# Unread TensorE products in the waits of a two-layer mixture-of-experts step

**Profiler page.** One profiled execution on the slowest core, in us unless ns is written; L12 is line 12 of the kernel. 1 busy time (PEld: TensorE's weight loads), 2 busy tenths in 40 slices (PEclk: granted clock), 3 DMA queues, 4 the chain that ended last, 5 costly groups with the idle time before them and its releaser, 6 DMA issues.

```text
span 1491.9 us, 14846 instructions
## 1 busy us (share of the span) xinstructions
PE 1287.9 (86%) x5760; PEld 584.5 (39%) x5760; DVE 328.2 (22%) x1086; ACT 259.9 (17%) x569; POOL 120.1 (8%) x167
## 2 busy tenths in 40 slices
PE   7999999689988998898884998769988989889892
PEld 5756544433323332333223775433333323323230
DVE  0153225522111111111004222431111111111004
ACT  1123340121111111111113000111111111111113
POOL 3101110100000100000001000100100010000001
PEclk9999799779999999999996999769999999999996
DMA  8840534939999999999998344349999999999983
GB/s 212 220 170 21 170 99 173 415 139 421 417 421 420 420 422 420 421 420 417 422 361 303 147 169 171 137 158 373 422 421 420 421 419 421 420 420 421 420 351 100
DMA packets 94940, 474.29 MB, mean 318 GB/s; under 512 B 16147, under 2 KB 21827, under 8 KB 78484
## 3 DMA queue, kind: packets, MB, share of 16 engines
q1 hardware_dynamic: 82700, 456.65, 76.1%
q0 software_dynamic: 11104, 13.80, 3.6%
q10 hardware_dynamic: 1064, 2.86, 0.7%
HBM read 474.85 MB, written 22.52 MB: 333 GB/s over the span
## 4 chain that ended last, share of the span: by engine, by line
PE 41%; DMA 37%; SPq 7%; issue 7%; DVE 5%; POOL 2%; ACT 1%; ACTq 0%; POOLq 0%; DVEq 0%
DMA mem<-w_exp_up 34%; PE bank L1577 9%; PE bank L1574 7%; SPq L406 7%; PE bank L1696 6%; PE bank L1589 4%; PE bank L1458 4%; PE bank L1270 4%; ACT mem L648 1%; PE bank L1421 1%; PE bank L1528 1%; DVE mem L1220 1%; DMA mem<-y_rows 1%; PE bank L1340 1%; PE bank L1358 1%
## 5 line engine op out<-in xcount | busy, mean ns | idle before, releaser
L1577 PE MATMUL bank<-mem 128*64 128x512 f32 x1024 | 497.5, 643 | 86.5 <-DMA mem<-w_exp_up 86.5
L1574 PE MATMUL bank<-mem 128*64 128x512 f32 x1024 | 507.4, 645 | 4.2 <-ACT mem L648 3.0
L1577 PEld LDWEIGHTS bank<-mem 128*64 128x64 f32 x1024 | 145.4, 147 | 349.6 <-issue 221.6
L648 ACT COPY mem<-bank 64x512 f32<-64x512 f32 (+7 forms) x351 | 169.8, 503 | 568.8 <-PE bank L1589 194.5
L1589 PE MATMUL bank<-mem 128*64 128x512 f32 x1024 | 241.9, 605 | 2.1 <-DVE mem L1192 2.1
L1187 DVE TENSOR_TENSOR mem<-mem,bank 64x512 f32<-64x512 f32 x64 | 44.3, 692 | 612.8 <-ACT mem L651 612.8
L1574 PEld LDWEIGHTS bank<-mem 128*64 128x64 f32 x1024 | 141.5, 147 | 78.4 <-issue 70.6
L1270 PE MATMUL bank<-mem 128*128 128x128 f32 (+4 forms) x790 | 123.8, 290 | 54.8 <-DVE mem L1059 15.3
L1270 PEld LDWEIGHTS bank<-mem 128*128 128x128 f32 (+4 forms) x790 | 89.2, 166 | 151.7 <-issue 104.4
L651 ACT ACTIVATE mem<-bank 64x512 f32<-64x512 f32 x64 | 37.6, 588 | 590.4 <-PE bank L1577 590.4
L1589 PEld LDWEIGHTS bank<-mem 128*64 128x64 f32 x1024 | 70.7, 138 | 122.0 <-issue 115.6
(11 more groups left out here) (184 smaller groups left out, 622.3 us busy)
## 6 DMA issues: line engine op xcount, KB each, us to landing
mem<-w_exp_gate SPq DMA_DIRECT2D x64, 2048.0 KB, 33.0
mem<-w_exp_up SPq DMA_DIRECT2D x64, 2048.0 KB, 31.4
mem<-w_exp_down SPq DMA_DIRECT2D x64, 2048.0 KB, 35.2
mem<-w_conv_in SPq DMA_DIRECT2D x6, 2048.0 KB, 19.8
mem<-w_attn_in SPq DMA_DIRECT2D x5, 2048.0 KB, 16.6
mem<-w_attn_out SPq DMA_DIRECT2D x1, 4096.0 KB, 16.4
mem<-cache_k_a SPq DMA_DIRECT2D x16, 256.0 KB, 2.5
mem<-y_rows SPq DMA_DIRECT2D x8, 512.0 KB, 6.3
```

The source lines that it names most:

```text
L648: return nc.scalar.copy(out, in_)
L1574: mm(out[0:CAP, :], x[:, c, :], wg[:, c, :], start=c == 0, stop=c == DC - 1)
L1577: last = mm(out[CAP:2 * CAP, :], x[:, c, :], wu[:, c, :], start=c == 0, stop=c == DC - 1)
```

**Old kernel.**

| what | value |
|---|---|
| time, median of 3 executions (lowest to highest) | 1493.34 us (1493.04 to 1494.23) |
| span of the profiled execution, first to last instruction | 1491.9 us |
| mean granted TensorE clock | 0.915 |
| TensorE matmul busy | 1287.9 us (86%) |
| VectorE busy | 328.2 us (22%) |
| ScalarE busy | 259.9 us (17%) |
| chain of work that ended last | PE 41%, DMA 37%, SPq 7%, issue 7%, DVE 5% |
| HBM traffic over the span | 333 GB/s |

**Task.**

```python
def hier_moe(x, w_rg, b_rg, w_re, b_re, w_gate, w_up, w_down):
    p_group = softmax(x2 @ w_rg + b_rg)
    g_val, g_idx = top_k(p_group, 1)
    logit_e = (x2 @ w_re + b_re).reshape(-1, N_GROUPS, EXPERTS_PER_GROUP)
    logit_e = take_along_axis(logit_e, g_idx[:, :, None], axis=1)[:, 0]
    e_val, e_loc = top_k(softmax(logit_e), 2)
    gates = g_val * e_val / sum(e_val)
    # expert: (silu(x @ w_gate[e]) * (x @ w_up[e])) @ w_down[e]
    y = routed_experts(x2, e_idx, gates, w_gate, w_up, w_down)

for layer in range(2):
    h = attn_mixer(x, ...) if layer == 0 else conv_mixer(x, ...)
    x = layer_norm(alpha * x + h, ...)
    x = layer_norm(alpha * x + hier_moe(x, ...), ...)
```

**Patch.** A helper multiplies a 128x128 matrix of ones with the 128x512 constants into PSUM bank 0, n times; nothing reads the result. It is called at three places of the routing of each layer, ahead of the first gather's transposes, and ahead of and between the conv layer's transposes. Two semaphore waits are added in front of two of these places.

```diff
+        def keep_clock(n):
+
+            for _ in range(n):
+                mm(bank[0][:, :], ONE, CST, start=True, stop=True)
+
...
             logits(layer, 1)
             ranks(layer, 0)
             project(1, 1, feat, w)
+            keep_clock(6)
             logits(layer, 2)
             ranks(layer, 1)
+            keep_clock(3)
             ranks(layer, 2)
+            keep_clock(3)
...
             for q in range(2):
                 find_rows(q)
+            pe.wait_ge(ix_ready, NPAIR * layer + 1)
+            keep_clock(4)
             gathered(0)
             step(0, 0, None)
             output(0, 0)
...
         last.then_inc(cv_in_T, 1)
+        pe.wait_ge(ln_stat, 4)
+        keep_clock(3)
         for j in range(3):
             pe.wait_ge(ln_done, 3 + j + 1)
             transpose_x(2, [j])
+            if j < 2:
+                keep_clock(1)
         pe.wait_ge(xT_evac, 18)
```

**Predicted.** TensorE waits for VectorE, GpSimd and the row gather, and everything after waits for the first expert's products. 10 us from both routings plus about 2 ahead of the conv layer give 12 us: 1481 us, range 1475 to 1490.

**Outcome.** Change in run time: -0.54%.

The change took the kernel from 1493.78 us (median of 4, 1493.04 to 1494.35) to 1486.26 us (median of 4, 1484.31 to 1489.61): a ratio of 0.9946, 95% interval 0.993 to 0.9962, so 5.7 to 10.5 us faster, about half of one per cent. The forecast was 1481 us.

What follows compares the result with a forecast made beforehand.

Steps and rivals of the forecast that it cites:

- What bounds there: In the routing: TensorE waits for VectorE, GpSimd and the row gather; a microsecond won moves the weight stream and end by one.
- Where the gain was looked for: Routing transposes, logits, ranks: 4.7 us less; first expert's products: about 2; at best 6.5 us a routing, 5 expected.
- The size of a product: Second projection's 128x512 products read as sixteen in 7.11 us, 0.44 us each; six cover 2.7 of the 6.22 us wait.
- The products fit their waits even at half clock and add nothing: Added products in their waits: six times 0.88 us is 5.3 us at half clock, so they should add nothing.
- The clock will fall again for part of the time: In the routings: waits are not filled to the end, so 5 us a routing is expected instead of at best 6.5.
- The conv layer: Ahead of the conv layer, after an 8.57 us wait: transposes at 1.97 us, conv products at clock 0.89; about 2 us won.
- The strongest way to the other side: Clock stays low and products overrun their waits by half to one microsecond at eight places: about 1498 us; slower 0.04.

**Why the prediction was right in direction and range, and its gain too large.**

The forecast was a gain of 12 us, 10 in the two routings and 2 ahead of the conv layer. Measured were 7.5 us (5.7 to 10.5).

**The main cause.** The change makes the kernel faster because the first expert of each layer, and the conv layer, start at a granted clock of 1.00 instead of about 0.5 (from 310 to 315 us it was 0.57 before and is 1.00; from 810 to 815 us 0.50 before and is 1.00). From the start of the gathered rows' transposes to the end of the first expert's gate and up products TensorE needed 12.88 and 12.54 us in the two routings before, and 9.22 us in both after: 3.66 and 3.32 us. The conv stretch, from the start of the last normalisation to the end of the conv products, fell from 98.85 to 96.56 us: 2.29 us. Together that is 9.27 us. The first routing and the conv products before (the second ranks and the wait ahead of them; the gathered rows' transposes and the wait ahead; the index products behind the first expert; the conv products):

```profile
293.79 1.20 PE L1538 MATMUL bank<-mem 128*128 128x32 f32 x4 [3.06 <-DVE mem L1101]
...
305.65 1.98 PE L1270 MATMUL bank<-mem 128*128 128x128 f32 x8 [3.34 <-DMA mem<-x_rows,mem]
...
318.53 0.92 PE L1597 MATMUL bank<-mem 128*128 128x2 f32 x6
...
813.07 94.87 PE bank L1696 x384
```

After, where the transposes start at 307.91 us, the index products and the conv products:

```profile
317.13 0.92 PE L1605 MATMUL bank<-mem 128*128 128x2 f32 x6
...
811.28 93.40 PE bank L1710 x384
```

**What bounds there: right.** It was said that the whole stream of weights waits for the first expert, so that a microsecond there moves the end by one. In the first layer the second expert's down products came 3.44 us earlier and the last expert's 3.30 us earlier; the two agree within 0.5 us in all seven traces of changed kernels. In the second layer 3.53 us became 2.33 at the last expert, and in the seven the two differ by 1.2 to 2.0 us, either way.

**Where the gain was looked for: only in part right.** At best 4.7 us a routing were expected in the transposes, logits and ranks ahead of the gather, and about 2 under the first expert (together 6.7, written as 6.5), and 5 of these were forecast. Ahead of the first expert nothing was won: GpSimd issued the gather 0.8 us earlier, but the gathered rows' transposes started 0.33 us later than before in one routing and 0.26 us earlier in the other. From there on 3.3 to 3.7 us were won, 0.9 of them in those transposes (1.98 to 1.04 us), which the sum had left out. That the time still fell into the range owes something to luck: one place gave more than was forecast and made up for part of what the other did not give.

**The size of a product: the step that failed.** The prediction read sixteen records of 128x512 in 7.11 us as sixteen products of 0.44 us. A float32 product of this shape is two such records: the projection that was read is eight products, 37 added products are 74 records in the profile, and six took 5.31 us at full clock, 0.88 each. So the fillings were twice as long as forecast. They covered 5.3 us of the first wait, not 2.7. The Trainium skill (Perfetto Trace Analysis, Engine Utilization) puts the array's output rate at 307.2 G elements a second and halves it for one form of float32, FP32_LOW_HIGH. At the halved rate the 65,536 outputs of such a product would take 0.43 us (an estimate from the page's figures); the rows show 0.88 and name no form, and the measurement decides.

**"The products fit their waits even at half clock and add nothing": wrong.** Three products ran at half clock, 5.19 us, in a wait that had been 3.06 us, and the second ranks started 1.95 us after VectorE had finished their input. Four products, 5.10 us, ran past the landing of the gathered rows: their transposes started 4.7 us after GpSimd's gather in both routings (303.20 to 307.91 us in the first) where it had been 3.6 and 4.2 (302.05 to 305.65 us in the first). Even at the forecast 0.88 us the four would have taken 3.5 us in a wait of 3.34. What the faster logits and ranks had won was spent on these overruns; that is why a routing gave 3.4 to 3.5 us up to the second expert, and not the 5 forecast.

When the overruns were taken out (one product for three, two for four) the transposes started 1.9 and 1.0 us earlier than with the whole change, but the clock was at half again under the ranks, the transposes (1.97 us) and the first gate and up products: from the transposes' start to the end of these took 11.9 and 11.8 us for 9.2. The down products behind them ran at full clock in turn, 3.65 us for 5.24, and the kernel was as fast as with the whole change (0.9939 to 0.9979). With 128x256 products of 0.44 us, the size that the prediction had counted with, nothing overran, nothing was won ahead of the gathered rows in the first routing (35.02 us from the second projection for 35.01), and 2.78 us were won by the first expert; again the time could not be told from that of the whole change (0.9934 to 0.9977).

**"The clock will fall again for part of the time": right.** It was 0.72 from 290 to 300 us, and the three products ahead of the second ranks ran at half clock though the wait ahead of the logits had been filled but for 1.06 us.

**The parts alone.** The four products ahead of the gathered rows' transposes are what reaches the first expert: alone they won 2.1 and 1.1 us in the two routings up to the second expert's down products, and with them the kernel took 1491.9 us against 1493.7 (0.9977 to 1.0). With the twelve in the routing alone the gather was issued 0.8 us earlier, but the clock fell again in the wait for the gathered rows, and the 0.6 and 0.2 us that were left at the second expert are less than such a stretch scatters (up to 1.0 us). Together the two places won 3.4 and 3.5 us, more than the sums of 2.7 and 1.4: behind the faster logits and ranks the four products start 1.2 us earlier, and in the second routing they also take 5.12 us instead of 6.23, so that the gathered rows' transposes start 1.3 and 2.3 us earlier than with the four alone; from there to the end of the first expert's gate and up products both kernels take the same 9.2 us.

**The conv layer: right in size.** 2 us were forecast, 2.29 measured in the stretch, and the same 2.3 us appear in all five traces that have these products (96.55 to 96.56 us; 98.85 to 100.37 in the three without). With them alone the kernel took 1495.3 us against 1493.7, no gain (0.9991 to 1.0027): untouched stretches of that run's trace were longer by as much, and whether that was chance stays open.

**The strongest way to the other side** was put at 1498 us, if the clock stayed low and eight places overran. Overruns came at two places a routing, but the clock rose at the first expert and the conv layer, and the end was 1486.3 us.

**What to carry to other kernels.**

In these runs an unread product in a wait was worth what the work right behind that wait gained, and cost whatever it ran past the wait's end; so look first at the wait in front of the longest dense work that the rest depends on, here the first expert's products. Size a filler from its own records in a trace, counting records per product, and at the low clock as well as at the full one, since the same fillers ran at either here. Judge each place by the same two points of the chain in several runs: here the time outside the touched stretches moved by as much as one place is worth.

**What the runs showed of the hardware that had not been expected.**

The same instructions take different times from run to run according to where the granted clock falls. From the end of the conv products to the second projection of the next routing, where nothing was added, three traces of kernels with and without the change show 42.01 us (before), 40.27 (after) and 43.51 (after, a second execution): after the same 3.6 us of idle time the transposes took 1.80, 1.04 and 1.88 us. The Trainium skill (TensorE: Matmul & The Clock Gate, What's actually happening) says that the monitor behind the clock is not tied to the kernel's start, so that one kernel shows a different number of slow matmuls in different runs. These traces agree in the outcome, 1.04 and 1.88 us with the same kernel; what set the moment of the fall they do not show.

The whole change won 3.53 us in the second routing, up to the second expert's down products, of one profiled execution and 7.16 us in that of another. In the latter the logits took 1.98 us instead of 2.65 and the products ahead of the gathered rows 3.70 instead of 5.12, so these ended before the rows had landed (0.97 us of idle time), and the first expert's down products 3.65 instead of 5.25: the same fillers overrun or fit by the clock at which they happen to run.

The full clock under one piece of work did not last into the next. With the whole change the gate and up products of the first expert ran at a granted clock of 1.00, and the down products right behind them took 5.24 us, while with fewer fillers the gate and up products began at half clock and the down products took 3.65. Why is not shown.
